# Another order of the stages in a hybrid gMLP / HGRN2 decoder block

**Trace summary.** One profiled execution on the slowest core, in us unless ns is written; L12 is line 12 of the kernel. 1 busy time (PEld: TensorE's weight loads), 2 busy tenths in 40 slices (PEclk: granted clock), 3 DMA queues, 4 the chain that ended last, 5 costly groups with the idle time before them and its releaser, 6 DMA issues.

```text
span 3638.7 us, 57916 instructions; the slowest of 8 cores (3619.7 to 3638.7 us)
## 1 busy us (share of the span) xinstructions
PE 3355.8 (92%) x18433; PEld 1594.3 (44%) x18433; DVE 1778.4 (49%) x2955; ACT 1739.8 (48%) x2905; POOL 935.6 (26%) x697
## 2 busy tenths in 40 slices
PE   4559999999999999999999999999999999999996
PEld 1224454444544444454444445444454544445442
DVE  2223655555365544536554464555536455553643
ACT  2424545445454544545455454544545454554532
POOL 0002322233222213322222232222222222232323
PEclk9879999999999999999999999999999999999998
DMA  8997444445344444434444443444544444454351
GB/s 202 240 219 201 150 153 161 167 152 182 126 170 154 160 168 155 166 135 163 165 162 167 161 157 137 162 159 157 188 151 152 142 162 166 157 182 147 121 177 69
DMA packets 97922, 588.00 MB, mean 162 GB/s; under 512 B 10582, under 2 KB 14806, under 8 KB 40284
## 3 DMA queue, kind: packets, MB, share of 16 engines
q1 hardware_dynamic: 90396, 559.13, 43.2%
q0 software_dynamic: 7232, 25.17, 4.9%
HBM read 548.57 MB, written 60.82 MB: 167 GB/s over the span
## 4 chain that ended last, share of the span: by engine, by line
PE 60%; DVE 15%; DMA 9%; issue 7%; POOL 5%; ACT 3%; DVEq 1%; SPq 0%; ACTq 0%; POOLq 0%
PE ps_PB L266 33%; PE ps_PB L276 16%; DMA s_wslot<-wsc 4%; POOL s_X L1159 3%; DVE s_cm L746 3%; PE ps_PB L408 3%; PE ps_TB L284 3%; DMA s_X<-wblk 2%; DVE s_bQ L959 2%; DVE s_bKF L777 2%; DVE s_gvt L880 2%; DVE s_wt L788 1%; ACT s_junk L656 1%; POOL s_stat L1048 1%; DMA s_S<-x 1%
## 5 line engine op out<-in xcount | busy, mean ns | idle before, releaser
L266 PE MATMUL ps_PB<-s_HB,s_wslot 128*128 128x512 bf16 x7168 | 1602.0, 380 | 86.3 <-ACT s_bZT L479 38.7
L266 PEld LDWEIGHTS ps_PB<-s_HB,s_wslot 128*128 128x128 bf16 x7168 | 690.1, 98 | 886.4 <-issue 107.2
L276 PE MATMUL ps_PB<-s_wslot,s_HB 128*128 128x512 bf16 x3072 | 711.2, 389 | 96.5 <-DVE s_wt L788 58.4
L276 PEld LDWEIGHTS ps_PB<-s_wslot,s_HB 128*128 128x128 bf16 x3072 | 299.8, 100 | 471.5 <-issue 155.0
L1048 POOL TENSOR_TENSOR s_stat<-s_stat,s_neghalf 128x1 f32<-128x1 f32 (+2 forms) x272 | 249.1, 916 | 717.5 <-DVE s_stat L839 321.8
L746 DVE TENSOR_TENSOR_SCAN s_cm<-s_rm,s_lf 128x512 f32<-128x512 f32 x128 | 155.5, 1215 | 522.8 <-ACT s_lf L519 522.7
L1072 POOL TENSOR_TENSOR s_bMA<-s_wt,s_bMA 128x512 bf16<-128x512 f32 x128 | 172.4, 1366 | 611.9 <-DVE s_wt L788 611.9
L1083 POOL TENSOR_TENSOR s_Sst<-s_Sst,s_el 128x1024 f32<-128x1024 f32 x60 | 119.3, 1989 | 688.1 <-DVE s_Sst L1022 572.2
L408 PE MATMUL ps_PB<-s_wslot,s_HB 128*128 128x512 bf16 x1024 | 243.6, 381 | 0.0
L266 PE MATMUL ps_PB<-s_bZT,s_wslot 128*128 128x512 bf16 x1024 | 231.3, 379 | 0.4 <-DVE s_bZT L886 0.4
L479 ACT ACTIVATE s_bZT<-ps_PB 128x512 bf16<-128x512 f32 x256 | 148.0, 602 | 164.1 <-PE ps_PB L266 162.5
(11 more groups left out here) (113 smaller groups left out, 4012.2 us busy)
## 6 DMA issues: line engine op xcount, KB each, us to landing
s_wslot<-wsc SPq DMA_DIRECT2D x396, 1024.0 KB, 5.5
s_S<-x SPq DMA_DIRECT2D x16, 2048.0 KB, 8.1
s_X<-x SPq DMA_DIRECT2D x16, 2048.0 KB, 11.5
y<-s_X SPq DMA_DIRECT2D x64, 512.0 KB, 4.3
s_wslot<-wblk POOLq DMA_DIRECT2D x20, 1024.0 KB, 16.7
wsc<-s_wslot SPq DMA_DIRECT2D x20, 1024.0 KB, 17.5
s_X<-wblk SPq DMA_DIRECT2D x6, 2048.0 KB, 25.4
wsc<-s_HB SPq DMA_DIRECT2D x6, 1024.0 KB, 14.0
```

The source lines that it names most:

```text
L266: m = pe.matmul(PB[b][:, :], w[:, kc, cb * 128:(cb + 1) * 128], rhs[:, kc, :], start=kc == 0, stop=kc == 7)
L276: m = pe.matmul(PB[b][:, :], lhs[:, kc, tb * 128:(tb + 1) * 128], w[:, kc, :], start=kc == 0, stop=kc == 7)
```

**Old kernel.**

- median of 3 runs: 3633.46 us (3632.31 to 3863.37)
- the profiled execution: its time, span of its slowest core: 3640.27 us, 3638.7 us
- spans of the 8 cores: 3619.7 to 3638.7 us
- TensorE busy: 3355.8 us (92%)
- VectorE / ScalarE / GpSimd busy: 1778.4 (49%) / 1739.8 (48%) / 935.6 us (26%)
- chain that ended last: TensorE 60%, VectorE 15%, DMA 9%, issue 7%, GpSimd 5%, ScalarE 3%
- HBM: 167 GB/s over the span

**Computes.**

```python
h = rms_norm(x, g_pre)
u, v, z_a, q, f, inp, z_b, a_a, a_b = split(h @ w_in)          # 9 groups of 1024 columns
y_a = (gelu(u) * spatial(layer_norm(gelu(v))) * silu(z_a)) @ w_branch_a
forget = lb + (1 - lb) * sigmoid(f)                            # a running product along time
o = hgrn2_chunked(silu(q) * c, 1 - forget, log(forget), inp)   # state 128 x 128 in each of 8 heads
y_b = (rms_norm(o) * silu(z_b)) @ w_branch_b
merged = sigmoid(a_a) * y_a + sigmoid(a_b) * y_b
x = x + rms_norm(merged @ w_out, g_post)
e = p @ w_ple
gate = sigmoid(x @ w_ple_gate + b_ple_gate)
x = x + rms_norm(e * gate, g_ple)
```

**Modification.** The stages of TensorE become q, f, values, WB, u, WO, v, z_a, WG with PL, a_a. The weight stream follows. On ScalarE the values are evacuated in the first four steps of the forget chain instead of steps 3 to 6, u comes ahead of the squares of WO, the casts of x1 move from u to v, z_a moves ahead of WG, and the squares of the next x move from z_a into WG. They get a scratch tile of their own. On VectorE WB is evacuated in the last four steps of the forget chain instead of the first four, and the product of u and z_a (gz) goes ahead of WG. The sync queue requests a_a's second block ahead of the stores of y.

```diff
-    junk = sb("junk", [128, D], BF16)
+    junk = sb("junk", [128, 512], BF16)
+    junkx = sb("junkx", [128, D], BF16)
...
     @block.tensor
-            if prv:
-                for jo in range(8):
-                    prod_F(BLK_WB, "WB", z, jo, HB[z % 2])
             if cur:
                 for half in range(2):
                     for tb in range(NB):
                         prod_T(2 * G_INP, "INP", g, tb, half, hT(g))
             if prv:
+                for tb in range(NB):
+                    wait_evac(("ob", z, tb))
+                for jo in range(8):
+                    prod_F(BLK_WB, "WB", z, jo, HB[z % 2])
+            if cur:
+                for jo in range(8):
+                    prod_F(2 * G_U, "U", g, jo, hT(g))
+            if prv:
                 pe.wait_ge(s_mg, 8 * z + 8)
                 ...
-            for jo in range(8):
-                if cur:
-                    prod_F(2 * G_U, "U", g, jo, hT(g))
-                if prv and jo % 2 == 1:
-                    tr_x1(z, jo // 2)
             for half in range(2):
                 for tb in range(NB):
                     if cur:
                         prod_T(2 * G_V, "V", g, tb, half, hT(g))
+                    if prv and tb % 2 == 1:
+                        tr_x1(z, 2 * half + tb // 2)
+            if cur:
+                for jo in range(8):
+                    prod_F(2 * G_ZA, "ZA", g, jo, hT(g))
             ...
-            for jo in range(8):
-                prod_F(2 * G_ZA, "ZA", g, jo, hT(g))
...
     @block.scalar
-                    if 3 <= j < 7:
-                        ev_INP(g, 2 * (j - 3))
-                        ev_INP(g, 2 * (j - 3) + 1)
+                    if j < 4:
+                        ev_INP(g, 2 * j)
+                        ev_INP(g, 2 * j + 1)
...
                         act.activation(out=junk[:, 0:512], in_=gvt[tb % 2][:, half * 512:(half + 1) * 512],
                                        func=AF.Square, accum_out=st_wg(tb, half)).then_inc(s_egsq, 1)
+                    if nxt:
+                        x_sq(g + 1, tb)
...
     @block.vector
-                if prv and j < 4:
-                    ev_WB(z, 2 * j)
-                    ev_WB(z, 2 * j + 1)
+                if prv and j >= 4:
+                    ev_WB(z, 2 * j - 8)
+                    ev_WB(z, 2 * j - 7)
...
+            if cur:
+                for j in range(8):
+                    evac_wait(("ZA", g, j))
+                    ...
             if prv:
                 for tb in range(NB):
                     wg_e(z, tb)
                     ...
-            for j in range(8):
-                evac_wait(("ZA", g, j))
-                ...
             if nxt:
                 x_ms(g + 1)
                 x_scale(g + 1, 0)
                 x_scale(g + 1, 1)
...
     @block.sync
                 if cur:
-                    upto((g, 2 * G_ZA))
+                    upto((g, 2 * G_ZA + 1))
+                    upto((z, BLK_WG))
                     if nxt:
                         load_x(g + 1)
                 ...
                 if cur:
-                    upto((g, 2 * G_AA))
+                    upto((g, 2 * G_AA + 1))
                 for tb in range(NB):
                     store_y(z, tb)
```

More of the change, by code:

```diff
@@ L194, in build @@
         if g < NT:
-            stream += [(g, b) for b in gb(G_Q, G_F)]
+            stream += [(g, b) for b in gb(G_Q, G_F, G_INP)]
         if g > 0:
@@ L198, in build @@
         if g < NT:
-            stream += [(g, b) for b in gb(G_INP)]
+            stream += [(g, b) for b in gb(G_U)]
         if g > 0:
@@ L202, in build @@
         if g < NT:
-            stream += [(g, b) for b in gb(G_U, G_V)]
+            stream += [(g, b) for b in gb(G_V, G_ZA)]
         if g > 0:
@@ L206, in build @@
         if g < NT:
-            stream += [(g, b) for b in gb(G_ZA, G_AA) + [BLK_WA, BLK_WA + 1] + gb(G_ZB, G_AB)]
+            stream += [(g, b) for b in gb(G_AA) + [BLK_WA, BLK_WA + 1] + gb(G_ZB, G_AB)]
     place = {gb_: i for i, gb_ in enumerate(stream)}
@@ L374, in _ @@
                     prod_F(2 * G_F, "F", g, jo, hT(g))
+            if cur:
+                for half in range(2):
+                    for tb in range(NB):
+                        prod_T(2 * G_INP, "INP", g, tb, half, hT(g))
             if prv:
@@ L380, in _ @@
             if cur:
-                for half in range(2):
-                    for tb in range(NB):
-                        prod_T(2 * G_INP, "INP", g, tb, half, hT(g))
+                for jo in range(8):
+                    prod_F(2 * G_U, "U", g, jo, hT(g))
             if prv:
@@ L502, in x_sq @@
                     act.wait_ge(s_xms, g)
-                if g > 1:
-                    act.wait_ge(s_egsq, 8 * (g - 1))
             if k > 0:
                 act.wait_ge(s_xsq, k)
-            act.activation(out=junk[:, :], in_=xin[:, tb, :], func=AF.Square,
+            act.activation(out=junkx[:, :], in_=xin[:, tb, :], func=AF.Square,
                            accum_out=st_x[:, tb:tb + 1]).then_inc(s_xsq, 1)
@@ L538, in wo_sq @@
                     act.wait_ge(s_wosq, k)
+                if k > 0 and tb + half == 0:
+                    act.wait_ge(s_egsq, 8 * z)
                 act.activation(out=junk[:, 0:512], in_=PB[b][:, :], func=AF.Square,
@@ L616, in _ @@
                     convert(2)
+            if cur:
+                for j in range(8):
+                    ev_F("U", g, j, AF.Gelu, guT)
             if prv:
                 for tb in range(NB):
-                    if tb == 0:
-                        act.wait_ge(s_xsq, 4 * min(g + 1, NT))
                     wo_sq(z, tb)
@@ L623, in _ @@
                         x1_cast(z, tb - 1) if tb < 3 else None
-            for j in range(8):
-                if prv and j == 0:
+            if cur:
+                act.wait_ge(s_KF, 8 * g + 8)
+            for i in range(8):
+                if prv and i == 0:
                     x1_cast(z, 2)
                 if cur:
-                    ev_F("U", g, j, AF.Gelu, guT)
-                if prv and j == 2:
+                    tb, half = i % NB, i // NB
+                    b = full(("V", g, tb, half))
+                    act.activation(out=xin[:, tb, half * 512:(half + 1) * 512], in_=PB[b][:, :],
+                                   func=AF.Gelu).then_inc(s_evac[b], 1)
+                if prv and i == 2:
                     x1_cast(z, 3)
-                if prv and j % 2 == 1:
-                    ev_tr("x1T", z, j // 2, HB[z % 2])
+                if prv and i % 2 == 1:
+                    ev_tr("x1T", z, i // 2, HB[z % 2])
             if g == 0:
                 convert(3)
+                convert(4)
             if cur:
[L636 to L641, removed]
+                for j in range(8):
+                    if j == 0 and prv:
+                        evac_wait(("WB", z, 7))
+                    ev_F("ZA", g, j, AF.Silu, bZT)
             if prv:
@@ L657, in _ @@
                                        func=AF.Square, accum_out=st_wg(tb, half)).then_inc(s_egsq, 1)
+                    if nxt:
+                        x_sq(g + 1, tb)
             if not cur:
                 break
[L660 to L667, removed]
+            if nxt and not prv:
+                for tb in range(NB):
+                    x_sq(g + 1, tb)
             if g == 0:
@@ L974, in _ @@
                 v_norm(g, 3)
+            if cur:
+                for j in range(8):
+                    evac_wait(("ZA", g, j))
+                    if j == 0:
+                        evac_wait(("U", g, 7))
+                    dve.tensor_tensor(out=bZT[:, j, :], in0=bZT[:, j, :], in1=guT[:, j, :],
+                                      op=ALU.mult).then_inc(s_gz, 1)
             if prv:
@@ L1127, in _ @@
                 cast_weights(8)
[L1128 to L1131, removed]
+            if prv:
+                for j in range(8):
+                    merge(z, j)
             if cur:
```

**After the run.** Change in run time: +3.5%.

| | before | changed |
|---|---|---|
| undisturbed executions | 3632.3, 3633.5 us | 3756.6, 3764.9 us |
| ratio, 95% interval | | 1.035 [1.030, 1.040] |
| profiled execution: its time, span | 3640.3, 3638.7 us | 3764.9, 3763.4 us |
| TensorE busy | 3355.8 us | 3389.7 us |
| span less TensorE busy | 282.9 us | 373.7 us |

All times from here on are of executions in which no core ran at a disturbed clock. The period of a tile is read between the first spatial products of tiles 1 and 15, divided by 14: 467.9 to 3473.7 us before, 457.5 to 3593.8 us in the changed kernel. So the loss between the two profiled executions has two parts: 90.8 us more idle time on TensorE and 33.9 us more busy time for the same 18433 matmuls.

What follows compares the result with a forecast made beforehand. The prediction took TensorE to bound the kernel, so changes in its waits change the time: 3633 - 74 (waits removed) + 127 (new spatial stall) is 3686; it predicted 3682 us, range 3640 to 3745.

Steps and rivals of the forecast that it cites:

- what the rest of the order saves: Values' wait for the branch-b banks and most of the weight waits in a_a go: about -74 us.
- the values' wait for the branch-b banks: Values' products, now straight after f and evacuated in the forget chain's first four steps: the 58.4 us wait should go.
- the waits on a weight block in a_a: Load of a_a's second half, no longer queued behind the output stores: most of 16.0 us of waits goes.
- the stall before the fourth spatial product: In a_a, right after the embedding: TensorE stalls some 8.5 us in each of 15 tiles, +127 us.
- The chain to the first evacuation: After the embedding: normalisation, GpSimd's addition and rsqrt, two scales, first spatial evacuation, about 17.4 us; TensorE needs 8.9 us.
- The last normalisation: VectorE's embedding chain: starts about 1.5 us earlier, so its last normalisation ends about 10.7 us after the embedding.
- The second term: GpSimd's part of the chain before the two scales: last addition, about 2.5 us, and rsqrt, about 1.
- the second gate block: Gate stage: the block is requested behind the load of x, which may cost a further us in each tile.
- "a few us" in the first tile: First tile: squares of the next x no longer hold up z_a, which may give back a few us.

**Why the prediction missed: the direction was right, the size was under half.**

The forecast was 3682 us, within 3640 to 3745, or 49 us more than before; it gave 0.30 to a kernel slower by over 2%. The measured time is about 3761 us, 128 us more and outside the range.

**Main cause.** z_a's 13.8 us of products used to run on TensorE while VectorE finished the older tile's embedding. With z_a ahead of the embedding, a_a and its spatial products follow at once, and TensorE waits for VectorE to evacuate the first spatial bank: 150.9 us in 15 tiles. With z_a alone put back between the embedding and a_a (with its evacuations, weights and requests), the kernel took 3535 to 3548 us, 0.974 of the time before; with z_a alone moved in the kernel before it took 3845 to 3849 us.

**Right: what the rest of the order saves.** The prediction took the values' wait for the branch-b banks (58.4 us) and the waits on a weight block in a_a (16.0 us) as gone, -74 us. Both went, in the changed kernel and in the one with z_a put back.

**Right in kind, too small: the stall before the fourth spatial product.** It was put at 8.5 us a tile, +127 us, and measured 10.1 us in the mean, +150.9. The chain to the first evacuation was summed to 17.4 us after the embedding's last product and took 19.5. Two terms were off. The last normalisation was taken to end 10.7 us after that product, on an estimate that VectorE starts the embedding 1.5 us earlier; it ended 11.9 us after it. VectorE did start earlier (with the gate block's wait removed, 17.6 us ahead of that product's end, and 14.1 us before the change), but that gained nothing: in every kernel that was run, the last normalisation starts 10.2 to 11.0 us after TensorE's last product of the embedding. That holds also with z_a put back, where the squares of the next x are out of the embedding, so those squares are not what held the chain up. By the trace, what holds the chain is TensorE's own order. ScalarE computes the gate of the second block's second half, and for that it waits for this half's product on TensorE (L648 before, L655 in the changed kernel). From there the first three normalisations follow each other at 6.9 us in both kernels. ScalarE's wait before and in the changed kernel:

```profile
1943.76 0.60 ACT L648 ACTIVATE s_wt<-ps_PB 128x512 f32<-128x512 f32 x1 [0.88 <-PE ps_PB L410]
```

```profile
2009.45 0.60 ACT L655 ACTIVATE s_wt<-ps_PB 128x512 f32<-128x512 f32 x1 [1.39 <-PE ps_PB L414]
```

The second term: GpSimd's issue of the load of p (0.79 us), which stands between its last addition and the rsqrt, was left out. It was there before as well, but the gz products then stood on VectorE over the same time. That VectorE's order makes the wait was shown by evacuating first: the wait fell to 3.6 us and the time to 3650 to 3655 us.

**Failed: the second gate block was named but not put in the sum.** The prediction said it "may cost a further us in each"; the wait was 29.5 us in total, about 2 us a tile, and slower products came behind it in some tiles. With the two requests swapped and nothing else, the kernel took 3723 to 3728 us, some 35 us less (middle to middle), more than the wait itself.

**Failed: the clock was left out altogether.** Every term took matmuls at the rate of the rows before. Behind a wait of 10.5 us the granted clock was 0.54, and the next product took 3.38 us instead of 1.89; behind waits of 2.8 and 3.6 us at the gate block it took 3.4. TensorE's busy time grew by 33.9 us for the same work; two profiles of one and the same kernel differed by 18 us in it, so the growth is clear and its size is not exact. With repeated products in the 10.5 us wait, which left 1.9 us of it, those behind it ran at full rate in six of 14 tiles, and the products behind the wait took 1.5 us less in the mean of the 14. The Trainium skill ("TensorE: Matmul & The Clock Gate", "Part 1: The HAM clock gate") gives an idle array half of the clock, 1.2 GHz; the granted clock of 0.54 behind the wait agrees.

The balance in the sum's own terms: -74 as waits gone, and -4.5 on short bank waits that the prediction left out (8.2 us behind the output projection gone, 3.7 us behind branch b new); +151 and +30 as waits come; +34 as busy time; together +135. Measured between the two profiles: +124.7. The difference lies ahead of the second tile, whose reading point comes 10.4 us earlier (457.5 instead of 467.9 us). So about 24 us of the miss are the stall's size, 30 the gate block's waits and 34 the slower products; against them stand the 4.5 us and what the first tile gave beyond the few that were expected.

**Near by luck: "a few us" in the first tile.** The prediction expected them because the squares of the next x no longer hold up z_a. The wait of 38.2 us in z_a did go, but waits of 8.2 us in z_a and 29.2 us in a_a came in its place. With z_a and the squares alone moved, the same point lies at 467.1 us, hardly earlier than before; with both put back it lies at 459.7 and 464.0 us. So the squares did not bring it. What goes with it instead is the wait for the evacuation of the first tile's values: 14.3 and 15.8 us where they kept their old place, 6.1 to 8.2 us in every kernel with the new one, where the point lies at 451.8 to 464.0 us. No run moved the values alone.

**What to carry to other kernels.**

A block of products that looks free to move may be the cover of another engine's lag. Before moving it, take the last engine's whole chain to the next bank, in its instruction order and with what other engines put into it, and set it against what TensorE has left to do in that time. Let the chain start at the product on TensorE that it really waits for: an engine that starts earlier gains nothing if it then waits for the same product. Then add for every new wait of some microseconds the slower products behind it, which here came to about a quarter of the loss. When a transfer is moved, ask what is requested just ahead of it and whether its user can wait for both.

**What the runs showed of the hardware that was not expected.**

A short wait can cost as much clock as a long one. Behind a wait of 10.49 us one product ran at the lower level (3.38 us) and the one after it at the full rate. Behind a wait of 3.57 us, with the first evacuations ahead of the next x, it was that product and part of the next:

```profile
1982.68 0.58 PE L306 MATMUL ps_PB<-s_RC,s_LC 12*128 12x512 bf16 x1 [3.57 <-DVE s_bZT L890]
...
1983.59 3.62 PE L267 MATMUL ps_PB<-s_HB,s_wslot 128*128 128x512 bf16 x8
...
1988.08 2.41 PE L267 MATMUL ps_PB<-s_HB,s_wslot 128*128 128x512 bf16 x8
```

3.62 us, then 2.41, where 1.89 is full rate. Cutting the wait from 10.1 to 3.6 us a tile gave back only 5.7 us of busy time in all. Shorter waits go both ways. In the kernel before, a wait of 2.06 us in one tile was followed by sixteen matmuls in 3.61 us, and a wait of 2.08 us in another by sixteen in 5.25 us. With the long wait filled by repeated products up to its last 1.9 us or so, the product behind it took 1.89 us in six tiles and 3.0 to 3.6 us in eight. No run here settles what decides between the two.
